# Hybrid Hyena/pool encoder layer on one core: gate applied to each group's product, semaphores of eight scopes cleared with an outer scope, x1 asked for one unit later

**Trace summary.** The page is one execution under the profiler, slowest core; times in us unless marked ns, Lnnn a source line. Parts: engine busy times, 40 slices in busy tenths (PEclk is TensorE's granted clock), DMA queues, the critical chain, the costliest instruction groups (busy, mean ns, idle before and its releaser), DMA issues. The chain is left out here.

```text
span 1239.3 us, 14298 instructions
## 1 busy us (share of the span) xinstructions
PE 1107.0 (89%) x4928; PEld 852.1 (69%) x4928; DVE 850.9 (69%) x1093; ACT 569.1 (46%) x745; POOL 12.5 (1%) x32
## 2 busy tenths in 40 slices
PE   3899589999999999889999988898898748999996
PEld 0277368888888777667888765676676527888884
DVE  6599784555454638359999445646989666787877
ACT  4078643444545345337777434334786633222210
POOL 0001000000000000000000000000000000000000
PEclk8799889999999999999999988999989968999998
DMA  9869953677675445778998578758898597375521
GB/s 350 284 199 310 326 206 120 211 238 245 222 247 170 146 142 188 245 197 254 276 279 244 176 205 259 237 192 240 267 295 249 190 347 226 132 220 163 171 88 64
DMA packets 154990, 273.25 MB, mean 220 GB/s; under 512 B 11488, under 2 KB 49504, under 8 KB 153253
## 3 DMA queue, kind: packets, MB, share of 16 engines
q1 hardware_dynamic: 151461, 266.74, 67.0%
q0 software_dynamic: 3168, 5.51, 1.9%
q10 hardware_dynamic: 288, 0.08, 0.0%
HBM read 178.95 MB, written 98.57 MB: 224 GB/s over the span
## 5 line engine op out<-in xcount | busy, mean ns | idle before, releaser
L176 PE MATMUL u_pp<-u_uhi,prj_whi 128*128 128x512 f32 x768 | 312.6, 407 | 21.5 <-DMA p_first<-in_t_kfirst 10.6
L177 PE MATMUL u_pp<-u_ulo,prj_whi 128*128 128x512 f32 x768 | 307.7, 401 | 0.0
L178 PE MATMUL u_pp<-u_uhi,prj_wlo 128*128 128x512 f32 x768 | 306.9, 400 | 0.0
L176 PEld LDWEIGHTS u_pp<-u_uhi,prj_whi 128*128 128x128 f32 x768 | 148.2, 193 | 64.5 <-issue 20.4
L178 PEld LDWEIGHTS u_pp<-u_uhi,prj_wlo 128*128 128x128 f32 x768 | 147.7, 192 | 35.1
L177 PEld LDWEIGHTS u_pp<-u_ulo,prj_whi 128*128 128x128 f32 x768 | 148.2, 193 | 33.2
L1241 DVE TENSOR_TENSOR p_alo<-p_a,p_ahi 128x1024 fp32r<-128x1024 f32 x32 | 39.2, 1225 | 101.0 <-ACT p_ahi L1182 101.0
L176 PE MATMUL end_ps<-end_whl,prj_whi 128*128 128x512 f32 x256 | 101.2, 395 | 2.4 <-DVE prj_wlo L2136 2.4
L178 PE MATMUL end_ps<-end_whl,prj_wlo 128*128 128x512 f32 x256 | 101.1, 395 | 0.0
L177 PE MATMUL end_ps<-end_whl,prj_whi 128*128 128x512 f32 x256 | 101.0, 395 | 0.0
L1182 ACT ACTIVATE p_ahi<-p_a 128x1024 fp32r<-128x1024 f32 x32 | 34.0, 1061 | 126.3 <-PE p_ps L178 121.7
(11 more groups left out here) (195 smaller groups left out, 1969.5 us busy)
## 6 DMA issues: line engine op xcount, KB each, us to landing
p_a<-kseq SPq DMA_DIRECT2D x32, 512.0 KB, 4.3
kfreq<-p_out SPq DMA_DIRECT2D x32, 512.0 KB, 5.2
xseq<-p_xo SPq DMA_DIRECT2D x32, 512.0 KB, 7.6
p_k_re<-kfreq SPq DMA_DIRECT2D x64, 256.0 KB, 6.1
p_k_im<-kfreq SPq DMA_DIRECT2D x64, 256.0 KB, 4.3
bseq<-p_out SPq DMA_DIRECT2D x32, 512.0 KB, 4.8
prj_ws<-in_t_win SPq DMA_DIRECT2D x24, 512.0 KB
kseq<-prj_row SPq DMA_DIRECT2D x22, 512.0 KB
```

The lines of the kernel that those rows point to most:

```text
L176: nc.tensor.matmul(out, w[0], m[0], start=start, stop=False, skip_group_check=True)
L177: nc.tensor.matmul(out, w[0], m[1], start=False, stop=False, skip_group_check=True)
L178: return nc.tensor.matmul(out, w[1], m[0], start=False, stop=stop, skip_group_check=True)
```

**Starting point.**

| what | us |
|---|---|
| median of 3 runs | 1243.82 |
| the three runs | 1240.30, 1243.82, 1246.71 |
| the profiled execution's own time | 1241.09 |
| its span, first to last instruction | 1239.3 |

**Modification.**

1. The scopes `flt`, `fs1`, `p1`, `p2`, `p3`, `p4`, `tail`, `p5` and `end` hand their semaphores to an outer one, which clears them when it is left; so that p3 and p4 have one in common, a scope `mid` is put around them. Of the 13 rounds of clearing and meeting, five are left, eight fewer: after `net`, `xin`, `pool`, `mid` and `prj`. The wait of all engines at the end of each block stays.
2. In p4 SP asks for x1(s+1) in step s and no longer for x1(s+2), so the wait is for z(s-1).
3. In `end` the weights are no longer multiplied by the gate; `w_high` waits for the load alone. `norm` multiplies the group's product by the gate into `o`, then adds `res`. The gate row is loaded in `end`, behind the last block of the weights. The last group does these steps, and its two normalising steps and its store, in two halves of 512 columns.

```diff
 class Scope:
-    def __init__(self, nc, tag, side="left"):
+    def __init__(self, nc, tag, side="left", cleared_with=None):
+        self.cleared_with = cleared_with or self
...
     def sem(self, name):
-        self.semaphores.append(self.nc.alloc_semaphore(f"{self.tag}_{name}"))
-        return self.semaphores[-1]
+        sem = self.nc.alloc_semaphore(f"{self.tag}_{name}")
+        self.cleared_with.semaphores.append(sem)
+        return sem
...
 def spectrum_product(...):
-            if tail:
-                for j in range(2):
-                    sp.wait_ge(gt.gated[j], 7)
-                tail.load_gate(sp)
             sp.wait_ge(stored, 16 * NU)
...
 def between_orders(...):
                     sp.dma_start(f32(itab[r][:, :, :, :]), tabs["iw1"][n, :, :, :, :]).then_inc(itab_in[r], 16)
+
+            def load_x1(n):
+                if n < GS:
+                    r = n % 2
                     after(sp, z_done[r], n // 2)
                     sp.dma_start(x1[r][:, :], vx_rows(vx, n)[:, :, DH:2 * DH]).then_inc(x1_in[r], 16)
...
             load_inv(0)
+            load_inv(1)
+            load_x1(0)
             load_fwd(0)
-            load_inv(1)
             load_fwd(1)
             for step in range(plan.lo, S):
                 if 0 <= step < GS:
                     load_inv(step + 2)
+                    load_x1(step + 1)
...
 def inverse_and_output(...):
             def store(n):
                 r = n % 2
+                if n == GS - 1:
+                    sp.wait_ge(half_out, 1)
+                    sp.dma_start(grouped_rows(out, n)[:, 0:CH], o[r][:, 0:CH]).then_inc(stored[r], 16)
                 sp.wait_ge(o_done[r], n // 2 + 1)
-                sp.dma_start(grouped_rows(out, n), o[r][:, :]).then_inc(stored[r], 16)
+                cols = slice(CH if n == GS - 1 else 0, D)
+                sp.dma_start(grouped_rows(out, n)[:, cols], o[r][:, cols]).then_inc(stored[r], 16)
...
             load_rest(0)
+            tail.load_gate(sp)
...
             def w_high(i):
-                act.wait_ge(w_scaled[i % 4], i // 4 + 1)
+                act.wait_ge(w_in[i % 4], 16 * (i // 4) + 16)
...
-            def w_scale(i):
-                dve.wait_ge(w_in[i % 4], 16 * (i // 4) + 16)
-                nc.vector.tensor_tensor(wf[i % 4], wf[i % 4], gate, ALU.mult).then_inc(w_scaled[i % 4], 1)
...
             def norm(n):
+                last = n == GS - 1
+                parts = [slice(0, CH), slice(CH, D)] if last else [slice(0, D)]
+                acc = ps[r][:, :, :].rearrange("p a b -> p (a b)")
                 dve.wait_ge(skip_done[r], used + 1)
-                dve.wait_ge(mm_done[r], used + 1)
-                nc.vector.tensor_tensor(res[r][:, :], ps[r][:, :, :].rearrange("p a b -> p (a b)"), res[r][:, :],
-                                        ALU.add).then_inc(sum_done[r], 1)
-                dve.wait_ge(sum_done[r], used + 1)
-                for h in range(2):
-                    nc.vector.bn_stats(stats[r][:, h, :], res[r][:, h * CH:(h + 1) * CH]).then_inc(stats_done[r], 1)
+                if n == 0:
+                    dve.wait_ge(gate_in, 16)
+                after(dve, stored[r], 16 * used)
+                for i, cols in enumerate(parts):
+                    if last and i == 0:
+                        dve.wait_ge(half_done, 1)
+                    else:
+                        dve.wait_ge(mm_done[r], used + 1)
+                    nc.vector.tensor_tensor(o[r][:, cols], acc[:, cols], gate[:, cols], ALU.mult).then_inc(weighed[r], 1)
+                    dve.wait_ge(weighed[r], used + 1 + i)
+                    nc.vector.tensor_tensor(res[r][:, cols], o[r][:, cols], res[r][:, cols],
+                                            ALU.add).then_inc(sum_done[r], 1)
+                    dve.wait_ge(sum_done[r], used + 1 + i)
+                    for h in ([i] if last else range(2)):
+                        nc.vector.bn_stats(stats[r][:, h, :], res[r][:, h * CH:(h + 1) * CH]).then_inc(stats_done[r], 1)
...
-            dve.wait_ge(gate_in, 16)
-            w_scale(0)
...
                 if step == -1:
                     gated_rows(0)
                     for i in range(4, KT):
-                        w_scale(i)
-                        if i > 4:
-                            w_low(i - 1)
-                    w_low(KT - 1)
+                        w_low(i)
```

More of the change, by code:

```diff
@@ L490, in group_rows, with filter_stage1 @@
     return seq.rearrange("(p m g) c -> p g m c", m=2, g=GS)[:, g, :, :]
-def filter_stage1(nc, t, tabs, fl, kseq, pj):
-    with Scope(nc, "fs1") as s:
+def filter_stage1(nc, t, tabs, fl, kseq, pj, owner):
+    with Scope(nc, "fs1", cleared_with=owner) as s:
         kf = [s.sb(f"k{b}", [P, 2, DH]) for b in range(3)]
@@ L1049, in post, with values_and_filters @@
             self.pool(dve, q)
-def values_and_filters(nc, t, tabs, pj, kseq, kfreq, vx, yp, pl, plan):
-    with Scope(nc, "p1") as s:
+def values_and_filters(nc, t, tabs, pj, kseq, kfreq, vx, yp, pl, plan, owner):
+    with Scope(nc, "p1", cleared_with=owner) as s:
         tn = Turned(nc, s, pj, pl.px, 0, 0)
@@ L1280, in _, with signal_stage1 @@
                         pl.post(dve, q)
-def signal_stage1(nc, tabs, pj, vx, xseq, yp, pl, plan):
-    with Scope(nc, "p2") as s:
+def signal_stage1(nc, tabs, pj, vx, xseq, yp, pl, plan, owner):
+    with Scope(nc, "p2", cleared_with=owner) as s:
         z = [s.sb(f"z{b}", [P, DH]) for b in range(3)]
@@ L1411, in _, with spectrum_product @@
                     pl.post(dve, q)
-def spectrum_product(nc, tag, tabs, t, pj, xseq, kfreq, bseq, gt, g2, plan, vx=None, tail=None):
-    with Scope(nc, tag) as s:
+def spectrum_product(nc, tag, tabs, t, pj, xseq, kfreq, bseq, gt, g2, plan, owner, vx=None, tail=None):
+    with Scope(nc, tag, cleared_with=owner) as s:
         tn = Turned(nc, s, pj, [s.ps(f"px{b}", [P, CH]) for b in range(2)], 12, 4) if vx is not None else None
@@ L1667, in _, with between_orders @@
                     ylow(step)
-def between_orders(nc, tabs, pj, vx, bseq, xseq, gt, g2, plan):
-    with Scope(nc, "p4") as s:
+def between_orders(nc, tabs, pj, vx, bseq, xseq, gt, g2, plan, owner):
+    with Scope(nc, "p4", cleared_with=owner) as s:
         x = [s.sb(f"x{b}", [P, 2, DH]) for b in range(2)]
@@ L1875, in grouped_rows, with inverse_and_output @@
     return a[0, :, :].rearrange("(m g) d -> g m d", g=GS)[g, :, :]
-def inverse_and_output(nc, t, tabs, pj, gt, tail, g2, yp, out):
-    with Scope(nc, "end") as s:
+def inverse_and_output(nc, t, tabs, pj, gt, tail, g2, yp, out, owner):
+    with Scope(nc, "end", cleared_with=owner) as s:
         x = [a[:, :, :] for a in tail.a] + [s.sb(f"x{b}", [P, 2, DH])[:, :, :] for b in range(2)]
@@ L2017, in product @@
                                  (whl[:, 0, k, cols], whl[:, 1, k, cols]), start and k == ks[0], stop and k == ks[-1])
+                    if n == GS - 1 and stop and h == 0:
+                        mm.then_inc(half_done, 1)
                 return mm
@@ L2176, in norm @@
                     dve.wait_ge(ln_in, 32)
-                nc.vector.scalar_tensor_tensor(out=res[r][:, :], in0=res[r][:, :], scalar=mv[r][:, 0:1], in1=ln_g,
-                                               op0=ALU.subtract, op1=ALU.mult).then_inc(scaled[r], 1)
+                for cols in parts:
+                    nc.vector.scalar_tensor_tensor(out=res[r][:, cols], in0=res[r][:, cols], scalar=mv[r][:, 0:1],
+                                                   in1=ln_g[:, cols], op0=ALU.subtract, op1=ALU.mult).then_inc(scaled[r], 1)
                 dve.wait_ge(root_done[r], used + 1)
@@ L2185, in norm @@
                 assert done[0] == STEPS * (used + 1)
-                dve.wait_ge(scaled[r], used + 1)
-                after(dve, stored[r], 16 * used)
-                nc.vector.scalar_tensor_tensor(out=o[r][:, :], in0=res[r][:, :], scalar=sm[r][:, 3:4], in1=ln_b,
-                                               op0=ALU.mult, op1=ALU.add).then_inc(o_done[r], 1)
-            dve.wait_ge(gate_in, 16)
-            w_scale(0)
+                for i, cols in enumerate(parts):
+                    dve.wait_ge(scaled[r], used + 1 + i)
+                    nc.vector.scalar_tensor_tensor(out=o[r][:, cols], in0=res[r][:, cols], scalar=sm[r][:, 3:4],
+                                                   in1=ln_b[:, cols], op0=ALU.mult,
+                                                   op1=ALU.add).then_inc(half_out if last and i == 0 else o_done[r], 1)
             for step in range(-3, GS + 1):
@@ L2252, in encoder_layer @@
             with Scope(nc, "xin", "right") as w:
-                with Scope(nc, "flt", "right") as f:
+                with Scope(nc, "flt", "right", w) as f:
                     w.ring = [w.sb(f"xt{b}", [P, 2, CH]) for b in range(2)]
```

31 lines of the change are left out of this document (15 added, 16 removed).

**Effect.** The edit saved 1.2% of the run time.

The changed kernel took 1228.30 us (median of 4 runs, 1225.14 to 1229.54) against 1243.32 (4 runs of the kernel before): a ratio of 0.9883, interval 0.9862 to 0.9905, so 14.5 us faster, 12 to 17. The forecast was 1229.5 with a range of 1222 to 1239. Its profiled execution took 1225.14, its span is 1223.3 us.

The account below looks back on a forecast made before the run. The prediction took PE as the bound, apart from its waits, low clock and the stretches before and after its work. 3.6 + 7.0 + 6.4 - 0.5 - 4.0 = 12.5 us off 1241.1 gave 1228.6, forecast as 1229.5, range 1222 to 1239.

Parts of the forecast that it names:

- Seams: Between stages: removing eight clearing rounds gains 3.6 us here; 4.7 at most, 2.4 if most of a round is clearing.
- All five engines take part, so nothing covers it: Between stages: SP's 7.6 us in 13 waits, 0.58 a round, was taken as time no other work hides.
- Middle stage: p4: x's request no longer stands behind the wait for z; 7.0 us gained, bounds 0 and 12.9.
- 4.4 of idle: p4: the part of PE's 15.6 us of waits for x's low part that the change could remove.
- The floor of 1.6: p4: 1.6 us of PE idle stays in each of seven pauses, for ACT's and DVE's work after an `inv`.
- the clock's dips: p4: five low-clock stretches after PE's pauses, 1.7 us each; a third of them counted as gain.
- the first rival: p4: transfers take the gain, so 7.0 falls to 0 or 1 and the time is 1235.5 to 1236.5; chance 0.22.
- the third rival: p4: x1 becomes the late load, DVE's gating waits for it, kernel slower at about 1248 us; chance 0.03.
- Start of `end`: Start of `end`: without DVE's weight multiplies and the early gate row, the first `product` comes sooner; 6.4 us gained.
- lower bound of 3.9: Start of `end`: least gain, if transfers gain nothing and the clock costs one dip's 1.7 us more.
- A group: Groups in `end`: DVE's extra multiply is hidden in its idle time, but the sum may delay `pooled`; 0.5 us lost.
- The tail: After PE's last `turn`: three `norm`s each take 1.25 us more and the halves 0.28; 4.0 us lost, bounds 3.4 and 4.6.

Follow-up runs that it names:

- e9_x1_three: Kernel before with a third x1 buffer in p4, x1 still requested right ahead of the next x: 1241.13 us, ratio 0.9981 to the kernel before.
- e13_x1_three_after: Changed kernel with a third x1 buffer in p4, x1 requested one unit sooner but behind x: 1235.55 us, ratio 0.9943 to the kernel before.
- e5_gate_early: Changed kernel with the gate row requested at the end of p5 again, ahead of the last stage's weights: ratio 0.9935 to the kernel before.
- e4_whole: Changed kernel with the last group's norm and store whole in place of halves: 1230.98 us, ratio 0.9912 to the kernel before.
- e12_skip_first: Changed kernel with the skip term ahead of the gating in DVE's order in the last stage: 1229.38 us, ratio 0.9905 to the kernel before.
- e8_all3: Changed kernel with three x and x1 buffers and two high-part buffers in p4, low part written over x: 1238.03 us, ratio 0.9953 to the kernel before.

**Why the prediction was right, point by point.**

**Seams: wrong, 3.6 for 1.8.** The step that failed is "All five engines take part, so nothing covers it", and with it the choice near the upper end. The price was read from SP's waits, and eight rounds did go; but two lay where PE stands 10.5 us for a transfer anyway, and the clearing moved: a round that stays costs 0.9 where one cost 0.58. PE's own waits for the meetings, 9.8 to 8.9, were the rows to read. The lower bound named in the text, 2.4, was nearer.

**Middle stage: right, 7.0, its terms less so.** p4 is 7.5 shorter in the table, of which 0.7 is the seam ahead of it: 6.8; alone the part gave 6.0 by the profile, 6.2 by the runs. The terms: 4.4 of idle was 3.7 in this trace (15.6 to 11.9), but 1.7 to 3.7 over the five with the changed p4. The floor of 1.6 is there in three pauses (1.57); the first had been 0.99 already, so a floor under all seven was too much, and three stayed above it (1.94 to 2.47). Of the clock's dips two in five went, 3.4 us, where 2.6 were counted. So the sum came out because the two errors offset each other, and that is partly luck. The prediction also says that the clock was low after each pause: in its own trace it was after five of the seven, not after the first (0.99 us) nor after the sixth (2.68, at 775.21), and what decides is open. Two steps of the reasoning need mending. The wait is at most half of the cause (`e9_x1_three`); the place of x1 among the transfers, behind x and a unit later, makes the rest (`e13_x1_three_after`). So the first rival was closer than its chance of 0.22 said: it is what happens when x1 stays in front. And the third rival's mechanism is there, x1 late by up to 2.0 us, free as it was worked out to be.

**Start of `end`: right, 6.4.** From p5's end to the first `product` it is 30.9 us where 37.4 were: 6.5. (From the stage's first transfer, where the prediction wanted some 7, it is 5.8: that transfer itself goes out 0.7 sooner.) Over the kernels here the third turn lies at 48.4 to 50.0 with the multiplies (four kernels) and 41.1 to 43.7 without (nine, `e5_gate_early` aside). Inside it the sizes shifted: the last weights landed 1.2 us sooner (26.4 to 25.3 after p5's end; 1.9 counted), and from there to `product` it took 5.7 in place of 11.0, 5.3 sooner, where 5.8 less 1.3 for the clock had been counted. The clock's loss did not come in this trace: it was low for `turn` and `inv` (0.43 a matmul) as it had been before, and full when `product` began. In six of the ten traces without the multiplies it was still at half for a while after that, at a loss of 0.3 to 1.2 us before the third turn, but so it was in three of the four with them (0.3 to 0.9); it is not the change's. The prediction's lower bound of 3.9 does not come out of the terms it names (7.7 less 1.9 for the transfers, less 1.3 and 1.7 for the clock, is 2.8); the forecast does not rest on it.

**A group: right.** 0.5 was forecast; a group takes 13.00 where it took 12.98, 0.2 in all.

**The tail: right.** 4.0 forecast; from the last turn to the block's end 30.85 for 27.19, 3.7 lost. That the halves gain nothing is shown by `e4_whole`, that only what lies behind the last turn is paid for by `e12_skip_first`.

**The sum.** By these terms 1.8 + 6.8 + 6.5 - 0.2 - 3.7 = 11.2, against 12.5. The rest of the 16.0 between the profiles, 4.8, lies in `net`, `p2` and other places the change doesn't reach. That the forecast is within 1.2 us of the median is more than its terms deserve: the seams were 1.8 too high, and the time between runs of one kernel varies by 4 us and more.

**What to carry to other kernels.**

A meeting between stages costs what the engine that bounds them waits there, not what the queue that issues transfers waits; where the next stage stands for its first load, removing it gives nothing. When a load is late, look at its place among the transfers before giving it more buffers: asking for another operand sooner can make the one that matters land later. In a tail count only what stands behind the last result of the engine that had set the pace.

**What was not expected of the hardware.**

Beside POOL's TENSOR_TENSOR of 2.39 us, DVE's instruction of two SBUF operands, begun 0.06 us later, took 2.89 in place of 0.69. The Trainium skill (SBUF — State Buffer, "SBUF: two separate sides") says that DVE and GpSimd (POOL) share a pair of ports as an exclusive lock, taken too by a DVE instruction of two SBUF inputs against a POOL one that reads SBUF, and that the later one stands for the whole instruction of the other; this trace agrees there. By the page POOL's TENSOR_SCALAR, which reads SBUF too, should have held DVE's L2133 back, which has two SBUF operands: it began 1.0 us before POOL's shown end and took its 1.22 as ever, so the rows do not show a lock there. The one time that L2133 began behind POOL's TENSOR_TENSOR (0.1 us, at 1046.84) it took 3.38. The profile's spans on POOL are rough, so whether the TENSOR_SCALAR had done its reading by then is open.

Asked for sooner, the bytes did not come faster: with three buffers (`e8_all3`) x landed 8.6 us after its request (median), and p4 moved the same 30.8 MB at a mean of 221 GB/s (699 to 838 us), the changed kernel at 235 (695 to 826 us).
